# Differential attention with zero-filled q copies: score products over all 128 rows, q made one group ahead, one k block per group

**Trace summary.** One profiled execution on the slowest core, in us unless ns is written; L12 is line 12 of the kernel. 1 busy time (PEld: TensorE's weight loads), 2 busy tenths in 40 slices (PEclk: granted clock), 3 DMA queues, 4 the chain that ended last, 5 costly groups with the idle time before them and its releaser, 6 DMA issues.

```text
span 2517.3 us, 39458 instructions; the slowest of 8 cores (2505.3 to 2517.3 us)
## 1 busy us (share of the span) xinstructions
PE 2191.5 (87%) x12059; PEld 1774.7 (70%) x12059; DVE 1335.4 (53%) x2496; ACT 925.3 (37%) x1611; POOL 481.0 (19%) x781
## 2 busy tenths in 40 slices
PE   5999999898888899996498898989988998888883
PEld 4755555467776787786487787878877787777773
DVE  5557777848885443465323444534444344444465
ACT  5468777856775454432111111111111111111145
POOL 0000000004442000001022222222222222222246
PEclk9979999999997999996599999999999999999997
DMA  8010001010112232114899999999999999999997
GB/s 244 29 26 13 13 13 42 1 40 27 35 35 76 84 101 85 51 76 143 261 336 337 336 335 336 339 338 338 335 337 340 337 338 334 340 339 337 337 331 275
DMA packets 105842, 508.06 MB, mean 202 GB/s; under 512 B 15573, under 2 KB 16618, under 8 KB 71274
## 3 DMA queue, kind: packets, MB, share of 16 engines
q0 software_dynamic: 90432, 461.78, 57.4%
q1 hardware_dynamic: 15210, 43.76, 5.4%
HBM read 484.51 MB, written 26.21 MB: 203 GB/s over the span
## 4 chain that ended last, share of the span: by engine, by line
PE 64%; DMA 12%; DVE 11%; issue 6%; ACT 5%; POOL 1%; DVEq 1%; PEld 0%; ACTq 0%; PEldq 0%; SPq 0%; POOLq 0%
PE psum L1776 14%; DMA SR<-w_gate_up 9%; PE psum L1803 7%; PE psum L392 6%; PE psum L512 6%; PE psum L1199 5%; PE psum L1789 4%; PE psum L499 4%; DVE acc L1924 4%; PE psum L1745 3%; DMA RB<-w_gate_up 2%; PE psum L483 2%; PE psum L238 2%; PE psum L1761 2%; PE psum L847 1%
## 5 line engine op out<-in xcount | busy, mean ns | idle before, releaser
L1776 PE MATMUL psum<-RB,SR 128*128 128x256 f32 x3264 | 451.4, 293 | 35.3 <-DMA SR<-w_gate_up 33.7
L1776 PEld LDWEIGHTS psum<-RB,SR 128*128 128x128 f32 x3264 | 428.7, 199 | 63.2 <-issue 55.5
L1907 DVE TENSOR_TENSOR RB<-sgt,psum 128x256 fp32r<-128x256 f32 x256 | 107.6, 420 | 624.9 <-ACT sgt L1846 611.3
L1846 ACT ACTIVATE sgt<-psum 128x256 f32<-128x256 f32 x256 | 98.1, 383 | 844.5 <-PE psum L1776 838.2
L1924 DVE TENSOR_TENSOR acc<-acc,psum 128x512 f32<-128x512 f32 x448 | 286.8, 680 | 0.8 <-PE psum L1803 0.6
L1803 PE MATMUL psum<-RB 128*128 128x512 f32 x960 | 273.5, 407 | 14.8 <-DVE RB L1914 10.9
L599 ACT ACTIVATE SR<-psum 128x1024 fp32r<-128x1024 f32 x256 | 257.0, 1026 | 75.7 <-PE psum L499 68.0
L1712 POOL DMA_DIRECT2D SR<-w_down x204 | 108.8, 533 | 704.8 <-PE psum L1789 688.8
L392 PE MATMUL psum<-RA,SR 128*128 128x512 f32 x896 | 229.0, 404 | 3.5 <-DVEq L150 1.8
L1789 PE MATMUL psum<-SR,RB 128*128 128x512 f32 x816 | 221.8, 394 | 7.5 <-DVE RB L1907 6.4
L637 DVE TENSOR_TENSOR zacc<-zacc,SR 128x1024 f32<-128x1024 f32 x160 | 195.9, 1224 | 34.4 <-ACT SR L599 24.3
(11 more groups left out here) (315 smaller groups left out, 3278.0 us busy)
## 6 DMA issues: line engine op xcount, KB each, us to landing
SR<-w_gate_up POOLq DMA_DIRECT2D x204, 1024.0 KB
SR<-w_down POOLq DMA_DIRECT2D x204, 512.0 KB
RB<-w_gate_up POOLq DMA_DIRECT2D x52, 1024.0 KB, 47.0
RB<-w_down POOLq DMA_DIRECT2D x52, 512.0 KB, 47.7
x<-x SPq DMA_DIRECT2D x16, 512.0 KB, 7.1
SR<-w_hg POOLq DMA_DIRECT2D x16, 512.0 KB, 4.0
kvw<-w_kv POOLq DMA_DIRECT2D x16, 512.0 KB, 3.9
h<-wos SPq DMA_DIRECT2D x16, 512.0 KB, 2.6
```

The source lines that it names most:

```text
L1776: ins = pe.matmul(ps[4 + f % 2][:, h * 256:(h + 1) * 256], wgu_b[i][:, h, j, :], xs3[ex % 2][:, j, :], start=j == 0, stop=j == 7)
```

**Timings so far.**

- median of 3 runs: 2534.01 us (2529.88 to 2538.3)
- the profiled execution: time, span of its slowest core: 2518.88 us, 2517.3 us
- spans of the 8 cores: 2505.3 to 2517.3 us
- mean granted TensorE clock, by core: 0.934 to 0.944
- PE / DVE / ACT / POOL busy: 2191.5 (87%) / 1335.4 (53%) / 925.3 (37%) / 481.0 us (19%)
- L499, score products, 64 rows, 128x512, x512: 137.5 us busy
- L512, products with v, 128 rows, x512: 193.3 us busy
- L599, the exponential, 128x1024, x256: 257.0 us busy, 1026 ns each
- L637, z sums on DVE, 128x1024, x160: 195.9 us busy, 1224 ns each

**Task.**

```python
q = u_q.reshape(B, L, 2 * DA_HEADS, DA_QK_DIM).transpose(0, 2, 1, 3)
k = u_k.reshape(B, L, 2 * DA_HEADS, DA_QK_DIM).transpose(0, 2, 1, 3)
v = u_v.reshape(B, L, DA_HEADS, DA_V_DIM).transpose(0, 2, 1, 3)
q = apply_partial_rope(q, cos, sin) * (DA_QK_DIM ** -0.5)   # rotates 16 of 64 dimensions
k = apply_partial_rope(k, cos, sin)
...
s = jnp.einsum('bhqd,bhkd->bhqk', q_blk, k)
p = jax.nn.softmax(s, axis=-1).reshape(B, DA_HEADS, 2, Q_BLOCK, L)
a = p[:, :, 0] - lam * p[:, :, 1]
o = jnp.einsum('bhqk,bhkv->bhqv', a, v)
o = rms_norm(o, subln_g) * (1.0 - lambda_init)
```

**Modification.**

- k of a head keeps its place by rows (kT, two buffers). q is no longer stored for a whole head: each group has its own 512 queries in one of two buffers qZ of 128x1024. Columns 0 to 511 hold component 0 in rows 0 to 63, columns 512 to 1023 hold component 1 in rows 64 to 127; the other halves are set to zero once, by four VectorE memsets. The two score products of a step then both use all 128 rows of k and of one half of qZ.
- The q block of group g+1 is projected in steps 0 to 5 of group g; ScalarE copies rows 0 to 63 at step 6, VectorE rows 64 to 127 at step 7. In the first three heads, one k block of the next head is projected in steps 8 to 13 and copied by ScalarE at step 14. The 16 rotated rows go in by DMA, block by block.
- Ahead of step 0 there are 5 projections (k of head 0 and its first q block) instead of 8.
- The two products that spread 1/z (zinv_pe) use all 128 rows too, with two matrices that are 1/64 in one half of the rows and zero in the other; the second lies in identR until the mixer's output stage, which loads the identity then.
- Some semaphores are merged (left out below: waits on s_lnc and s_ln2 become waits on s_lnp with larger counts).

```diff
@@ -49,7 +49,7 @@
     sub_d = din("da_subln_g", [1, 128])
     lam_d = din("da_lam", [4, 64])
     c_ident = din("c_ident", [128, 128])
-    c_zsel = din("c_zsel", [128, 320])
+    c_zsel = din("c_zsel", [128, 448])
     lnc_d = din("ln_cols", [128, 32])
     c_ones = din("c_ones", [128, 128])
     c_tril = din("c_tril", [128, 128])
...
@@ -227,11 +226,11 @@
             for i in range(4):
                 pool.dma_start(out=Rb(4096 + i * 1024, 1024), in_=w_rot_d[i]).then_inc(s_rotw, 16)
             pool.dma_start(out=onesR, in_=c_ones).then_inc(s_zsel, 16)
-            pool.dma_start(out=identR, in_=c_ident).then_inc(s_zsel, 16)
-            pool.dma_start(out=zsel_t[:, :], in_=c_zsel).then_inc(s_zsel, 16)
+            pool.dma_start(out=zsel_t[:, :], in_=c_zsel[:, 0:320]).then_inc(s_zsel, 16)
+            pool.dma_start(out=identR, in_=c_zsel[:, 320:448]).then_inc(s_zsel, 16)
             pool.wait_ge(s_x[0], 32)
-            qk_w_pool(pool, 0)
-            qk_w_pool(pool, 1)
+            qk_w_pool(pool, 0, 0)
+            qk_w_pool(pool, 0, 1)
         def transpose4(pe, bank, src, b):
             for a in range(4):
...
@@ -398,8 +397,8 @@
         DZ = 13
-        NP = 7
-        qkT = [[Rb(b * 4096 + w * 2048, 2048) for w in range(2)] for b in range(2)]
+        kT = [Rb(0, 2048), Rb(4096, 2048)]
+        qZ = [Rb(6144 + i * 1024, 1024) for i in range(2)]
         E3 = [Rb(8192 + i * 1024, 1024) for i in range(4)]
         wrot = [Rb(4096 + i * 1024, 1024).rearrange("p (j c) -> p j c", c=128) for i in range(4)]
         wdv = Rb(8192, 4096).rearrange("p (j c) -> p j c", c=512)
@@ -411,14 +410,16 @@
         zacc, oab, zr = zacc_t[:, :], oab_t[:, :], zr_t[:, :]
         oa, ob = oab[:, 0:512], oab[:, 512:1024]
         zinv, osq = zr[:, 0:512], zr[:, 512:1024]
-        ones_lo, ones_hi, mean64 = zsel_t[:, 0:128], zsel_t[:, 64:192], zsel_t[:, 192:320]
+        ones_lo, ones_hi = zsel_t[:, 0:128], zsel_t[:, 64:192]
+        mean64 = [zsel_t[:, 192:320], identR]
         epsc = cols[:, 22:23]
         s_zsel, s_rtab = sem("tables_loaded"), sem("rope_tables_loaded")
         s_rotw, s_dvw = sem("rot_w_loaded"), sem("dv_w_loaded")
         s_qkw = [sem("qk_w_loaded%d" % i) for i in range(2)]
         s_rpj, s_rope = sem("rot_projected"), sem("rope_vector")
         s_vpj, s_vsa, s_vsv = sem("v_projected"), sem("v_stored_scalar"), sem("v_stored_vector")
-        s_pj, s_pjs, s_rot = sem("qk_projected"), sem("qk_stored"), sem("rot_moved")
+        s_pj, s_pjs, s_rot = sem("qk_projected"), sem("qk_stored_scalar"), sem("rot_moved")
+        s_qst = sem("q_stored_vector")
         s_ds, s_de, s_dav, s_dz = sem("da_scores"), sem("da_exp"), sem("da_av"), sem("da_z_added")
         s_zp, s_dev, s_drb = sem("da_z_summed"), sem("da_out_stored"), sem("da_zinv_spread")
         s_dsq, s_dss = sem("da_squared"), sem("da_square_sum")
@@ -426,14 +427,23 @@
-        def qk_w_pool(pool, i):
-            if i >= 2:
-                pool.wait_ge(s_pj, (5, 8)[i - 2] if i < 4 else 4 * (i - 1))
-            pool.dma_start(out=qkw_t[:, (i % 2) * 1024:(i % 2 + 1) * 1024], in_=w_qk_d[i]).then_inc(s_qkw[i % 2], 16)
+        def q_at(g):
+
+            return 5 + 2 * (g - 1) if g < 13 else 16 + g if g else 1
+
+        def k_at(hh, b):
+
+            return 5 + 2 * (4 * hh - 4 + b) + 1 if hh else (0, 2, 3, 4)[b]
+
+        def qk_w_pool(pool, hh, w):
+            if hh:
+                pool.wait_ge(s_pj, (q_at(4 * hh - 1) if w == 0 else k_at(hh - 1, 3)) + 1)
+            pool.dma_start(out=qkw_t[:, w * 1024:(w + 1) * 1024], in_=w_qk_d[2 * hh + w]).then_inc(s_qkw[w], 16)
         def da_pool(pool):
-            for i in range(2, 8):
-                qk_w_pool(pool, i)
+            for hh in range(1, 4):
+                qk_w_pool(pool, hh, 1)
+                qk_w_pool(pool, hh, 0)
             pool.wait_ge(s_ds, 192)
             pool.dma_start(out=Rb(0, 4096), in_=w_v_d).then_inc(s_hgv, 16)
             pool.wait_ge(s_dav, 256)
@@ -441,23 +451,30 @@
             for n in range(3):
                 slice_pool(pool, n)
+        def rot_sp(sp, m, w, hh, b):
+            sp.wait_ge(s_pjs, m + 1)
+            if w == 0:
+                sp.wait_ge(s_qst, 4 * hh + b + 1)
+            if m:
+                sp.wait_ge(s_rot, 32 * m)
+            for c in range(2):
+                r0 = 32 * hh + 16 * c
+                if w:
+                    dst = kT[hh % 2][64 * c:64 * c + 16, b * 512:(b + 1) * 512]
+                else:
+                    dst = qZ[b % 2][64 * c:64 * c + 16, c * 512:(c + 1) * 512]
+                sp.dma_start(out=dst.bitcast(F32), in_=rot[w][r0:r0 + 16, b * 512:(b + 1) * 512].bitcast(F32)).then_inc(s_rot, 16)
+
         def da_sp(sp):
             sp.wait_ge(s_rope, 24)
-            for m, (w, tb) in enumerate(HEAD0):
-                sp.wait_ge(s_pjs, m + 1)
-                if m:
-                    sp.wait_ge(s_rot, 32 * m)
-                cs = slice(tb * 512, (tb + 1) * 512)
-                for c in range(2):
-                    sp.dma_start(out=qkT[0][w][64 * c:64 * c + 16, cs].bitcast(F32), in_=rot[w][16 * c:16 * c + 16, cs].bitcast(F32)).then_inc(s_rot, 16)
-            for hh in range(1, 4):
-                for w in range(2):
-                    sp.wait_ge(s_pjs, 8 * hh + 4 * w + 4)
-                    for c in range(2):
-                        r0 = 32 * hh + 16 * c
-                        sp.dma_start(out=qkT[hh % 2][w][64 * c:64 * c + 16, :].bitcast(F32), in_=rot[w][r0:r0 + 16, :].bitcast(F32)).then_inc(s_rot, 16)
-
-        HEAD0 = ((1, 0), (0, 0), (0, 1), (0, 2), (0, 3), (1, 1), (1, 2), (1, 3))
+            for m, (w, b) in enumerate(HEAD0):
+                rot_sp(sp, m, w, 0, b)
+            for g in range(15):
+                rot_sp(sp, q_at(g + 1), 0, (g + 1) // 4, (g + 1) % 4)
+                if g < 12:
+                    rot_sp(sp, k_at(g // 4 + 1, g % 4), 1, g // 4 + 1, g % 4)
+
+        HEAD0 = ((1, 0), (0, 0), (1, 1), (1, 2), (1, 3))
         def first_proj_pe(pe, m):
             w, tb = HEAD0[m]
@@ -465,38 +482,43 @@
                 pe.wait_ge(s_qkw[w], 16)
             if m >= 2:
                 pe.wait_ge(s_pjs, m - 1)
+            if m == 3:
+                pe.wait_ge(s_qst, 1)
             projB(pe, qkw[w], tb, m % 2).then_inc(s_pj, 1)
-        def first_proj_act(act, m):
-            w, tb = HEAD0[m]
+        def store_act(act, m, w, hh, b, bank):
             act.wait_ge(s_pj, m + 1)
-            act.copy(qkT[0][w][:, tb * 512:(tb + 1) * 512], ps[m % 2]).then_inc(s_pjs, 1)
-
-        def proj_pe(pe, hh, b, js):
-            i = 2 * hh + b // 4
-            bank = 6
+            if w:
+                act.copy(kT[hh % 2][:, b * 512:(b + 1) * 512], ps[bank]).then_inc(s_pjs, 1)
+            else:
+                act.copy(qZ[b % 2][0:64, 0:512], ps[bank][0:64, :]).then_inc(s_pjs, 1)
+
+        def store_q_dve(dve, m, b, bank):
+            dve.wait_ge(s_pj, m + 1)
+            dve.tensor_copy(qZ[b % 2][64:128, 512:1024], ps[bank][64:128, :]).then_inc(s_qst, 1)
+
+        def proj_pe(pe, m, w, hh, b, js):
             if 0 in js:
-                pe.wait_ge(s_pjs, 8 * hh + b)
-                if b % 4 == 0:
-                    pe.wait_ge(s_qkw[i % 2], 16 * (i // 2 + 1))
+                pe.wait_ge(s_pjs, m)
+                pe.wait_ge(s_qst, 4 * hh + b if w == 0 else 4 * (hh - 1) + b + 2)
+                if b == 0:
+                    pe.wait_ge(s_qkw[w], 16 * (hh + 1))
             for j in js:
-                ins = pe.matmul(ps[bank], qkw[i % 2][:, j, :], hT[:, j, (b % 4) * 512:(b % 4 + 1) * 512], start=j == 0, stop=j == 7)
+                ins = pe.matmul(ps[6], qkw[w][:, j, :], hT[:, j, b * 512:(b + 1) * 512], start=j == 0, stop=j == 7)
             if 7 in js:
                 ins.then_inc(s_pj, 1)
         def scores_pe(pe, n):
             g, kc = divmod(n, 16)
             hh, qb = divmod(g, 4)
-            q, k = qkT[hh % 2]
-            if n in (0, 4, 8, 12):
-                pe.wait_ge(s_rot, (64, 192, 224, 256)[n // 4])
-            if n % 64 == 0 and n:
-                pe.wait_ge(s_rot, 256 + 64 * hh)
+            if kc == 0:
+                pe.wait_ge(s_rot, 32 * (q_at(g) + 1))
+            if qb == 0 and kc % 4 == 0:
+                pe.wait_ge(s_rot, 32 * (k_at(hh, kc // 4) + 1))
             if n >= 2:
                 pe.wait_ge(s_de, n - 1)
             for c in range(2):
-                r = slice(64 * c, 64 * c + 64)
-                ins = pe.matmul(ps[2 * (n % 2) + c], k[r, kc * 128:(kc + 1) * 128], q[r, qb * 512:(qb + 1) * 512], start=True, stop=True)
+                ins = pe.matmul(ps[2 * (n % 2) + c], kT[hh % 2][:, kc * 128:(kc + 1) * 128], qZ[g % 2][:, c * 512:(c + 1) * 512], start=True, stop=True)
             ins.then_inc(s_ds, 1)
         def av_pe(pe, n):
@@ -525,8 +547,7 @@
                 pe.wait_ge(s_dna, 4 * g + 2)
             else:
                 pe.wait_ge(s_dnv, 4 * g + 1)
-            r = slice(64 * c, 64 * c + 64)
```

(64 more changed lines are left out.)

**Estimate beforehand.** TensorE was taken to pace the attention. Gains of 25 us (groups), 4 (last four), 5.5 (entry) and 2 (slow start), less 1 for memsets, were put at 35 us, cut to 32 for new waits: 2502 us, range 2484 to 2520.

**After the run.** Run time went up by 0.91%.

The kernel became slower: a median of 2556.78 us (lowest 2553.61) against 2531.95 us before, a ratio of 1.0091 with a 95% interval of 1.0059 to 1.0122. The forecast was 2502 us.

The account below looks back on a forecast made before the run.

Parts of the forecast that it names:

- Switching TensorE between 64 and 128 rows costs 0.17 us a step.: Attention steps: going to 64 rows for the score pair and back costs about 0.17 us a step, 2.7 us a group.
- A group falls from 24.3 to 22.3 us (12 groups), from the work of TensorE plus some allowance.: Attention groups: TensorE's remaining work is 21 us, some 22.3 us a group expected; 2.1 us x 12 = 25 us gained.
- new waits, of the k projection on VectorE's q copy above all: Attention: allowance for new waits, which lowers the summed gain from 35 us to 32 us.
- The strongest way to slower: Attention: TensorE's waits bring the low clock; 80 us more at 0.52 cost about 40 us, about 2545 us; slower 0.07.
- The last four groups gain 1 us each.: Last four attention groups: little projection now, three q blocks added; 1 us gained each, 4 us.
- Three projections fewer at the entry give 5.5 us.: Entry before attention: three of eight first projections leave, 24 products at 0.23 us, 5.5 us gained.
- The slow clock at the start costs less.: Start of attention: clock 0.52 for some 24 us, where removing switches gives about 2 us.

**Why the prediction was wrong: a wait of TensorE on VectorE that the sum allowed too little for.**

The main cause of the loss: in 11 of the 12 groups with a k projection, that projection (step 8) waits until VectorE has copied its half of the q projection out of the PSUM bank that the two share. VectorE makes the copy after two z sums and two normalization operations; TensorE stands still for up to 1.9 us (20.4 us in all), ScalarE starves behind it, and in most groups the granted clock then drops for some 4 us (0.61 over the 4.4 us behind one such wait). With nothing changed but the place of VectorE's copy, ahead of the normalization operations of step 6, 15 groups of core 3 took 364.7 us instead of 390.4 us (361.0 us before the change), the clock from 200 to 425 us was 1.00 instead of 0.94, and the wait was gone. That the products now run over filled rows is not the cause: put back to 64 rows in the changed kernel, with the wait still there, they made a group 27.0 us long instead of 25.7 us at full clock. A second, smaller term is ScalarE, which stood ahead of its two copies for 27.5 us in all: with these one exponential later, and nothing else changed, the 15 groups took 379.9 us.

These are times of the attention. The time of the whole kernel did not confirm the repair: with VectorE's copy moved alone it took 2546.44 and 2553.14 us, and with ScalarE's copies moved too 2533.72 and 2531.06 us, where the kernel before took 2516.76 to 2539.78 us on the same chip; in these runs other cores were at a lower clock, at the start of the attention or behind it, and one of them was the slowest.

Point by point:

- *Switching TensorE between 64 and 128 rows costs 0.17 us a step.* Right in mechanism, too large in size. With VectorE's copy ahead of the normalization and ScalarE's copies one exponential later, 64-row score products made a group 25.4 us long and 128-row ones 24.1 us, both at full clock: 0.08 us a step. The forecast took its figure from one step in which TensorE did not wait (six products in 1.56 us, where six at 0.23 us take 1.38 us); a step in which TensorE waits anyway can hide part of it, which is an explanation that no run isolates. The pair itself was not the slow part, as the forecast had it: it took 0.42 us against 0.46 us for two products over 128 rows, and the loss lay in the pairs ahead of it and behind it (0.56 and 0.58 us). The Trainium skill, TensorEngine Tiling (Array Packing), section Key Properties, says that changing the tiling mode drains TensorE. The traces agree: with 128 rows the weight loads of core 3 stood idle 56 times ahead of the score products (54.2 us) and 15 times ahead of the products with v (15.8 us), and with 64 rows, in the same order, 255 times (120.3 us) and 254 times (74.2 us).
- *A group falls from 24.3 to 22.3 us (12 groups), from the work of TensorE plus some allowance.* This is the step that failed. Groups rose to 25.7 us where the clock held and to 27.2 to 27.6 us where it fell. The 24.3 us were too low to begin with, as an average over 14 groups of which three have little projection; the 11 groups with a k projection took 24.7 us before. The forecast took busy sums (TensorE 21 us, ScalarE 19.5 us, VectorE 19 us, the last two per 25 us and not per group) and allowed 3 us for "new waits, of the k projection on VectorE's q copy above all". The right wait was named and not sized: it cost 1.0 us in each of 11 groups, and the fall of the clock behind it another 1.6 us in 10 of them. It could have been, from the order of the program: the projection ends with step 5, VectorE's copy stands behind its work of steps 6 and 7, and the projection that needs the bank starts at step 8. Before the change, blocks were seven steps apart and ScalarE alone copied them, two exponentials after the projection's end.
- *The strongest way to slower: TensorE waits for ScalarE and VectorE in each group and is granted the low clock, 2545 us.* This is what happened, though "slower" had a chance of only 0.07, and at 2556.78 us. The stretches at the low clock were shorter than the 80 us of that estimate, some 4 us in each of 10 groups, and cost some 16 us instead of 40 us; the rest came from the waits and from gains that did not arrive. On one core the same wait of 1.86 us was followed by full clock and a group of 25.7 us, elsewhere by the low one and 27.3 us: the wait itself costs in each group, and the fall adds 1.6 us when it comes. The Trainium skill, TensorE: Matmul & The Clock Gate, section HAM oscillation — how this bites in real kernels, describes a wait for DMA that recurs in every tile, with the clock throttled again each time; here the wait is for a copy, and the trace agrees in most groups (7 to 10 of 11, by core) and not in all.
- *The last four groups gain 1 us each.* Wrong: groups 12 to 14 went from 22.5 to 23.4 us, and only the last gained, 0.3 us. There is no k projection in them, so no wait on the copy; what they got is a q projection of 8 products that they had not had, and ScalarE standing ahead of its copy of it (0.9 us). Which of the two made them longer was not separated: with ScalarE's copies one exponential later they took 23.4 us as well.
- *Three projections fewer at the entry give 5.5 us.* Wrong: the first score product came at 128.5 us instead of 124.1 us. TensorE waited 6.06 us for rotated rows. The expression for the place of the first q block, `5 + 2 * (g - 1) if g < 13 else ...`, gives 3 for g = 0, so that the scores wait for four blocks of moved rows instead of two. With 1 in its place the wait was 1.61 us and the first product came 5.5 us after the last two projections had begun instead of 10.0 us. That is 123.2 us on core 3, only 0.9 us sooner than before the change, so that the 5.5 us did not come even then; why is open.
- *The slow clock at the start costs less.* Not settled. The first group took 26.0 us instead of 29.4 us, but such a stretch was there on some cores before and after, and came back on others in the experiments.

Where the gain went even when the wait is mended: with VectorE's copy and ScalarE's copies both moved, 15 groups took 358.2 us, only 2.8 us less than before, though the 128-row form gives 1.3 us in each group with a k projection. The 11 groups with one won 7.0 us, and the three with a q projection alone lost 4.5 us. The new order costs about half of the gain by itself: with 64-row products and both moves a group takes 25.4 us on average, and before it took 24.7 us. The chain of waits of a group with both moves (core 1: start us, us, what) leaves TensorE for some 8 us at steps 6 to 9 (a chain of what released what, not idle time of TensorE):

```profile
299.72 1.04 ACT SR L617
...
301.20 1.23 DVE zacc L656
302.53 0.41 DVE zacc L656
...
303.78 0.69 DVE SR L498
304.51 0.76 DVE oab L676
305.36 0.70 DVE oab L678
...
306.68 1.02 ACT SR L617
...
307.83 0.70 PE psum L521 x2
```

VectorE's half of the q copy now lies in this chain, ahead of the normalization that ScalarE's square waits for. Moving the square a step later took most of that wait away and yet made the groups 24.4 to 24.5 us long; which part of the exchange among the three engines sets the 24.1 us stays open.

**What to carry to other kernels.**

When a copy out of a shared PSUM bank moves to an engine that works in order, count what stands ahead of it in that engine's line up to the moment when the bank is wanted again: four operations of 0.7 to 1.2 us here, against 1.3 to 1.5 us a step. Sums of busy time say nothing on this; with three engines at 70 to 90% of the time, the place of one 0.69 us copy was worth 25.7 us over 15 groups. And look at the counts of rewritten waits at their first value: a wait that is too strong still gives the right result, and shows only in the trace.

**What the runs showed of the hardware.**

- A stop of TensorE of 1.83 to 1.86 us, once in a group of 26 to 27 us, was followed by a granted clock of 0.61 over the next 4.4 us in most groups and by 1.00 in others, and not in the same groups on all cores. With VectorE's and ScalarE's copies both moved, a stop of 2.10 us in groups 12 to 14 was followed by 0.62 over 4 us on core 3 and by full clock on core 2, and one of 1.35 us in the groups ahead of them by full clock. The exponential (1.02 us) and the z sums did not change their durations with it.
- Two score products over 64 rows each, on different halves of the array, ran together (0.49 us for both) and yet a step with the pair took 0.08 us more than one with two products over 128 rows of which half are zeros. In the trace of before the extra time lies in the pairs of 128-row products ahead of it and behind it, 0.56 and 0.58 us where two such products take 0.46 us.
